# Latent attention scores and output projection as three rounded products instead of one full-precision product

## The diff under test

Queries, keys and attention outputs are each kept as a part rounded to the matmul's rounded type and the remainder; so are the projection's weights. A full-precision product becomes three rounded ones: rounded x rounded, rounded x remainder, remainder x rounded. ScalarE writes the rounded parts, VectorE the remainders. Remainders of six heads' keys lie in the weight ring's slots of the projection, whose loads wait until those heads' scores are done. The first block's scores are computed 256 columns wide instead of 128.

```diff
+        def kn_lo(c):
+            if c < 6:
+                s, _ = wuse("oo", c // 2 % 2, c // 4)
+                return wring_x[:, s, c % 2 * TK:(c % 2 + 1) * TK]
+            base = (23808, 19968)[c - 6]
+            return arena_x[:, base:base + TK]
...
-                            terms = scores(h, t, st_, 0, P)
+                            terms = scores(h, t, st_, 0, first_width)
...
-                        nc.vector.tensor_copy(hT[:, stat + h, t * P:(t + 1) * P], ps[:, s, 0:P]
-                                              ).then_inc(ps_free[s], 1)
+                        take_out(st, h, t, ps[:, s, 0:P]).then_inc(ps_free[s], 1)
+                    dve_more(eng, i)
...
         def mla_scores(h, t, st_, a, b):
-            r = slice((h % 2) * ROPE, (h % 2 + 1) * ROPE)
-            return [(qn[:, h, t * P:(t + 1) * P], kn[:, h, a:b]), (qr[r, h // 2, t * P:(t + 1) * P], krT[r, a:b])]
+            r, m, q = slice((h % 2) * ROPE, (h % 2 + 1) * ROPE), h // 2, slice(t * P, (t + 1) * P)
+            return [(qn_hi[:, h, q], kn_hi[:, h, a:b]), (qn_hi[:, h, q], kn_lo(h)[:, a:b]), (qn_lo[:, h, q], kn_hi[:, h, a:b]),
+                    (qr_hi[r, m, q], kr_hi[r, a:b]), (qr_hi[r, m, q], kr_lo[r, a:b]), (qr_lo[m][r, q], kr_hi[r, a:b])]
+
+        def mla_out_parts(st, h, t, src):
+            hi = o_hi[:, h, t * P:(t + 1) * P]
+            st.then(nc.vector.tensor_copy(hi, src))
+            return nc.vector.tensor_tensor(o_lo[:, h, t * P:(t + 1) * P], src, hi.bitcast(F32), ALU.subtract)
+
+        def act_oohi(act, n, part):
+            s, use = wuse("oo", n % 2, n // 2)
+            act.wait_ge(w_full[s], 16 * (use + 1))
+            a = slice(part * 1024, part * 1024 + 1024)
+            nc.scalar.activation(oohi[n][:, a], wring[:, s, a], ACT.Copy).then_inc(oohi_ready, 1)
+
+        def dve_oolo(dve, n, part):
+            dve.wait_ge(oohi_ready, 2 * n + part + 1)
+            s, _ = wuse("oo", n % 2, n // 2)
+            a = slice(part * 1024, part * 1024 + 1024)
+            nc.vector.tensor_tensor(wring_x[:, s, a], wring[:, s, a], oohi[n][:, a].bitcast(F32), ALU.subtract
+                                    ).then_inc(oolo_ready, 1)
...
+        def pe_oo():
+            for n in range(4):
+                s_w, _ = wuse("oo", n % 2, n // 2)
+                for c in range(2):
+                    s = take("oo", 2 * (n % 2) + c, n // 2)
+                    for prod, (w, h) in enumerate(((oohi[n], o_hi), (oohi[n], o_lo), (wring_x[:, s_w, :], o_hi))):
+                        for k in range(KD):
+                            if c == 0 and prod != 1 and k % 4 == 0:
+                                nc.tensor.wait_ge(oolo_ready if prod else oohi_ready, 2 * n + k // 4 + 1)
+                            for half in range(2):
+                                last = mm(pair(s)[:, half, :], w[:, k * 256 + c * P:k * 256 + (c + 1) * P],
+                                          h[:, k, half * HT:(half + 1) * HT], prod + k == 0, prod == 2 and k == KD - 1)
+                    filled(last, "oo", 2 * (n % 2) + c, n // 2)
...
             for c in range(HC):
                 s = full(act, "kn", c)
-                nc.scalar.activation(kn[:, c, :].rearrange("p (b n) -> p b n", b=2), pair(s, TK // 2), ACT.Copy
-                                     ).then_inc(ps_free[s], 1)
+                nc.scalar.activation(kn_hi[:, c, :].rearrange("p (b n) -> p b n", b=2), pair(s, TK // 2), ACT.Copy
+                                     ).then_inc(qkhi_ready, 1)
...
+            for c in range(HC):
+                dve.wait_ge(qkhi_ready, HC + c + 1)
...
+                s, _ = R.use("kn", c)
+                nc.vector.tensor_tensor(
+                    kn_lo(c).rearrange("p (b n) -> p b n", b=2), pair(s, TK // 2),
+                    kn_hi[:, c, :].bitcast(F32).rearrange("p (b n) -> p b n", b=2), ALU.subtract
+                    ).then_inc(ps_free[s], 1)
...
             att1[0]()
             done(pe, "att1", len(plan_c) - 1)
-            pe_out("oo")
+            pe_oo()
```

More of the change, by code:

```diff
@@ L262, in program @@
         krraw = arena[:, 24192:24192 + T]
+        qn_hi, qn_lo, qr_hi, kn_hi = exact(0, HC, T), fh[1], exact(5120, 4, T), exact(7680, HC, TK)
+        qr_lo = [fh[0][:, 4 + c, :] for c in range(4)]
+        kr_hi, kr_lo = arena_x[:, 22272:22272 + TK], arena_x[:, 23040:23040 + TK]
+        qrope = chunks(15104, 2, T)
+        o_hi, o_lo = fh[1], exact(0, HC, T)
+        oohi = [arena_x[:, base:base + WB] for base in (7680, 9984, 13824, 15872)]
         pC = tmp[:, 0:2 * T].rearrange("p (b t) -> p b t", b=2)
         aC = tmp[:, 2 * T:4 * T].rearrange("p (b t) -> p b t", b=2)
-        qraw = tmp[:, 4 * T:6 * T].rearrange("p (b t) -> p b t", b=2)
+        qraw = chunks(13824, 2, T)
         g_, beta, gcum, glast, eg, ed, el = (dsm[:, i, :, :, :] for i in range(7))
@@ L304, in program @@
             sem(n) for n in ("dhi_ready", "dlo_ready", "lead_ready", "left_ready", "left_pool_ready"))
+        qkhi_ready, rope_lo_ready, oohi_ready, oolo_ready = (
+            sem(n) for n in ("qkhi_ready", "rope_lo_ready", "oohi_ready", "oolo_ready"))
         hlo_ready, fhi_ready, flo_ready = sem("hlo_ready"), sem("fhi_ready"), sem("flo_ready")
@@ L440, in load @@
                 full(sync, pstage, pj, held[2])
+            if stage == "oo" and 2 * turn + j < 3:
+                full(sync, "att1", plan_c.index(("scores", (4 * turn + 2 * j + 1) * NT + NT - 1, 0)))
             if stage == "moe":
@@ L880, in dve_even_in, with attention @@
                 nc.vector.tensor_copy(vB[:, t, :], ps[:, s, 0:512]).then_inc(ps_free[s], 1)
-        def attention(heads, streams, stage, order, scores, values, probs, turned, item_base, stat):
+        def attention(heads, streams, stage, order, scores, values, probs, turned, item_base, first_width, take_out,
+                      act_more=lambda eng, i: None, dve_more=lambda eng, i: None):
             items = attention_items(heads)
@@ L900, in pe @@
                         if t == 0:
-                            terms = scores(h, t, st_, 0, P)
+                            terms = scores(h, t, st_, 0, first_width)
                             for n, (q, k) in enumerate(terms):
-                                last = mm(ps[:, s, 0:P], q, k, n == 0, n == len(terms) - 1)
+                                last = mm(ps[:, s, 0:first_width], q, k, n == 0, n == len(terms) - 1)
                         else:
@@ L970, in act @@
                         nc.scalar.activation(turned(i - 1)[:, 0:w], ps[:, s, 0:w], ACT.Copy).then_inc(ps_free[s], 1)
+                    act_more(eng, i)
             return pe, dve, act
@@ new lines, in diff_out @@
+        def diff_out(st, h, t, src):
+            return nc.vector.tensor_copy(hT[:, H + h, t * P:(t + 1) * P], src)
+        def mla_out_parts(st, h, t, src):
[7 more added lines that the diff above has]
+            nc.scalar.activation(oohi[n][:, a], wring[:, s, a], ACT.Copy).then_inc(oohi_ready, 1)
@@ new lines, in dve_oolo, with act_early_oo @@
+        def dve_oolo(dve, n, part):
[4 more added lines that the diff above has]
+                                    ).then_inc(oolo_ready, 1)
+        def act_early_oo(act, i):
+            if OO_ITEM <= i < OO_ITEM + 4:
+                act_oohi(act, (i - OO_ITEM) // 2, (i - OO_ITEM) % 2)
@@ new lines, in dve_early_oo, with act_late_oo, dve_late_oo @@
+        def dve_early_oo(dve, i):
+            if OO_ITEM < i <= OO_ITEM + 4:
+                dve_oolo(dve, (i - OO_ITEM - 1) // 2, (i - OO_ITEM - 1) % 2)
+        OO_ITEM = 6 * NT + NT - 1
+        def act_late_oo(act):
+            full(act, "att1", len(plan_c) - 1)
+            for n in (2, 3):
+                for part in range(2):
+                    act_oohi(act, n, part)
+        def dve_late_oo(dve):
+            for n in (2, 3):
+                for part in range(2):
+                    dve_oolo(dve, n, part)
@@ L982, in program @@
         att0 = attention(H, 2, "att0", plan_b, diff_scores, lambda h, b: vB[:, b, h * P:(h + 1) * P],
-                         lambda i, s: pB[:, (i % 2) * 2 + s, :], lambda i: aB[:, i % 2, :], 0, H)
+                         lambda i, s: pB[:, (i % 2) * 2 + s, :], lambda i: aB[:, i % 2, :], 0, P, diff_out)
         att1 = attention(HC, 1, "att1", plan_c, mla_scores, lambda h, b: vC[:, b, h * P:(h + 1) * P],
-                         lambda i, s: pC[:, i % 2, :], lambda i: aC[:, i % 2, :], H * NT, 0)
+                         lambda i, s: pC[:, i % 2, :], lambda i: aC[:, i % 2, :], H * NT, 256, mla_out_parts,
@@ L994, in quad @@
+                         act_early_oo, dve_early_oo)
         def quad(ap):
@@ L1673, in act_odd_qkv @@
                 s = full(act, "uqn", c)
-                nc.scalar.activation(qn[:, c, :].rearrange("p (b n) -> p b n", b=2), pair(s), ACT.Copy, scale=scale
-                                     ).then_inc(ps_free[s], 1)
```

(36 more changed lines are left out.)

## The computation

```python
def softmax_attend(q, k, v):
    s = jnp.einsum('bhqd,bhkd->bhqk', q, k).astype(f32) * (q.shape[-1] ** -0.5)
    p = jax.nn.softmax(s, axis=-1)
    return jnp.einsum('bhqk,bhke->bhqe', p, v.astype(f32))

def mla_project(h, w_in, q_norm, kv_norm, w_uq, cos, sin):
    ...
    q = (rmsnorm(cq, q_norm) @ w_uq).reshape(B, L, H_C, NOPE_C + ROPE_C)
    ckv = rmsnorm(ckv, kv_norm)
    if cos is not None:
        q = jnp.concatenate([q[..., :NOPE_C], apply_rope(q[..., NOPE_C:], cos, sin)], axis=-1)
        kr = apply_rope(kr, cos, sin)
    return q.transpose(0, 2, 1, 3), ckv, kr

def mla_keys_values(ckv, kr, w_ukv):
    B, L, _ = ckv.shape
    kv = (ckv @ w_ukv).reshape(B, L, H_C, NOPE_C + V_C)
    k = jnp.concatenate([kv[..., :NOPE_C], jnp.broadcast_to(kr[:, :, None, :], (B, L, H_C, ROPE_C))], axis=-1)
    return k.transpose(0, 2, 1, 3), kv[..., NOPE_C:].transpose(0, 2, 1, 3)

def mla_output(o, w_out):
    B, _, L, _ = o.shape
    return o.transpose(0, 2, 1, 3).reshape(B, L, H_C * V_C).astype(w_out.dtype) @ w_out
```

## Where the time went without the edit

| what | us |
| --- | --- |
| median of three runs (2654.82 to 2658.88) | 2656.54 |
| profiled execution, its own time | 2652.94 |
| span of its trace | 2651.1 |

### Profiler output for the unedited kernel

How to read it: one execution, slowest core, us unless ns; L and a number is a source line. 1 busy time by engine, 2 the same in 40 slices (tenths; PEclk the granted TensorE clock), 3 DMA queues, 4 the chain that set the end, 5 groups by cost and what they waited for, 6 DMA issues and landing times.

```text
span 2651.1 us, 34319 instructions
## 1 busy us (share of the span) xinstructions
PE 2358.5 (89%) x13870; PEld 1983.6 (75%) x13871; DVE 1009.2 (38%) x1457; ACT 867.9 (33%) x1237; POOL 456.8 (17%) x258
## 2 busy tenths in 40 slices
PE   6999987748899999989889999869898888898994
PEld 3777665538767999989866566669797778897883
DVE  2211265455723122142101343133345676634544
ACT  2211234212114111131222232133345666644544
POOL 0000001463002000020000000033214444423311
PEclk8998987759999999999999999969999999999997
DMA  7111102950421122112211000026447788866755
GB/s 286 49 63 49 40 32 90 346 192 24 165 98 64 64 80 80 53 51 77 86 44 50 17 1 1 0 118 228 172 171 259 294 320 315 321 207 222 254 184 167
DMA packets 70074, 353.62 MB, mean 133 GB/s; under 512 B 12112, under 2 KB 17872, under 8 KB 37296
## 3 DMA queue, kind: packets, MB, share of 16 engines
q1 hardware_dynamic: 65200, 337.28, 34.8%
q0 software_dynamic: 4736, 14.26, 1.5%
HBM read 318.06 MB, written 33.46 MB: 133 GB/s over the span
## 4 chain that ended last, share of the span: by engine, by line
PE 62%; issue 16%; POOL 9%; DVE 6%; ACT 4%; DMA 2%; SPq 0%; POOLq 0%; DVEq 0%; ACTq 0%
PE ps L558 59%; POOL wring_x L1845 5%; PE ps L695 1%; PE ps L913 1%; POOL tmp L1069 1%; ACT arena L965 1%; POOL tmp L1067 1%; POOL arena_x L1556 1%; DMA xT<-in_x 1%; DVE tmp L1354 1%; DVE att L935 1%; DVE tmp L1294 1%; DMA wring<-in_w_mod 1%; POOL rows L2028 0%; ACT hT L686 0%
## 5 line engine op out<-in xcount | busy, mean ns | idle before, releaser
L558 PE MATMUL ps<-hT,wring 128*128 128x320 f32 x1472 | 405.7, 438 | 12.3 <-ACT hT L686 10.6
L558 PEld LDWEIGHTS ps<-hT,wring 128*128 128x128 f32 x1472 | 283.4, 193 | 134.7 <-issue 20.2
L1845 POOL TENSOR_TENSOR wring_x<-wring,arena_x 128x2048 fp32r<-128x2048 f32 (+1 forms) x60 | 276.4, 4615 | 495.8 <-ACT arena_x L1839 495.8
L558 PE MATMUL ps<-arena_x,hT_x 128*128 128x256 f32 x2464 | 328.9, 291 | 20.9 <-issue 20.9
L558 PEld LDWEIGHTS ps<-arena_x,hT_x 128*128 128x128 f32 x2464 | 311.2, 196 | 24.5 <-issue 22.4
L1839 ACT ACTIVATE arena_x<-wring 128x2048 fp32r<-128x2048 f32 x153 | 283.3, 1854 | 93.0 <-DMA wring<-in_w_mgu 92.2
L558 PE MATMUL ps<-arena_x 128*128 128x512 f32 (+2 forms) x1144 | 255.8, 378 | 29.1 <-DVE arena_x L2014 13.3
L558 PEld LDWEIGHTS ps<-arena_x 128*128 128x128 f32 x1144 | 205.3, 203 | 60.4 <-issue 25.3
L1845 DVE TENSOR_TENSOR wring_x<-wring,arena_x 128x2048 fp32r<-128x2048 f32 (+1 forms) x90 | 222.8, 2476 | 69.4 <-ACT arena_x L1839 69.4
L558 PE MATMUL ps<-arena 128*128 128x128 f32 (+3 forms) x680 | 174.3, 413 | 7.1 <-ACT arena L965 4.8
L558 PE MATMUL ps<-wring_x,hT_x 128*128 128x256 f32 x1120 | 151.9, 284 | 2.9 <-POOL wring_x L1845 2.9
(11 more groups left out here) (290 smaller groups left out, 2903.7 us busy)
## 6 DMA issues: line engine op xcount, KB each, us to landing
wring<-in_w_mgu SPq DMA_DIRECT2D x105, 1024.0 KB, 5.7
wring<-in_w_mod SPq DMA_DIRECT2D x48, 1024.0 KB, 9.7
wring<-in_w_mdn SPq DMA_DIRECT2D x30, 1024.0 KB, 5.2
wring<-in_w_gu SPq DMA_DIRECT2D x22, 1024.0 KB, 4.8
wring<-in_w_mdn SPq DMA_DIRECT2D x20, 768.0 KB, 4.3
wring<-in_w_ev SPq DMA_DIRECT2D x14, 1024.0 KB, 5.2
rows<-hT SPq DMA_DIRECT2D x1, 12288.0 KB, 34.9
wring<-in_w_dn SPq DMA_DIRECT2D x16, 704.0 KB, 4.2
```

What stands on the lines that cost most here:

```text
L558: return nc.tensor.matmul(out, lhsT, rhs, start=first, stop=last)
L1845: eng.tensor_tensor(wslot_x[s][:, 0:size], wslot[s][:, 0:size], whi[b % 6][:, 0:size].bitcast(F32), ALU.subtract).then_inc(ready, 1)
```

## Timing with the edit

Run time went down by 0.72%.

| what | before | after |
| --- | --- | --- |
| median of six runs, us | 2655.95 | 2640.4 |
| lowest to highest, us | 2654.0 to 2668.91 | 2630.93 to 2641.77 |
| profiled execution, us | 2652.94 | 2640.99 |
| span of its trace, us | 2651.1 | 2639.1 |

The ratio of after to before is 0.9928, with a 95% interval of 0.9904 to 0.9952: the kernel became 0.5 to 1.0% faster. Between the medians lie 15.6 us; the forecast was 11 us.

What follows compares the result with a forecast made beforehand. TensorE was taken to bound both the scores and values loop and the output projection. The terms, -7 (projection) - 4 (loop) + 0.5 (last output), sum to about -11 us: forecast 2645.5 us, range 2638 to 2652.

Steps and rivals of the forecast that it cites:

- What bounds both places: Scores and values loop and output projection: TensorE is the bound, busy 155.70 of 159.40 us and 69.19 of 69.20 us.
- the added copies and subtractions: Before the loop: new remainders cost VectorE some 20 us, hidden because it is idle for 68 us of that stretch.
- The projection, forecast at 7 us gained: Output projection: three rounded products take 0.48 to 0.49 us against 0.54 us, so about 62 us instead of 69.2 us.
- The 0.163 us: Price of one rounded record of 320 columns, from 135.3 us for 832, used for projection and scores.
- The scores, forecast at 4 us gained in the loop: Loop: about 6 us gained on 32 long items, 3 us lost on eight short ones, 1 us of that given back.
- a long item: Scores in the loop: 12 rounded products and four turns take 2.7 us against 2.90 us, 0.2 us gained per item.
- A short item's scores: Loop, eight short items: six products of 256 columns with two turns take 1.2 us, up from 0.80 us.
- the second operation on the last output: End of the loop: the second operation per output shows once, after the last output, about 0.5 us.
- the subtractions of the projection's weights: Weights' parts: first two column blocks made under the loop, the others under the projection, with no cost in the sum.
- The rival: Scores: each rounded product pays the turn, 4.2 us against 2.90, 42 us lost, about 2,690 us; chance of slower 0.06.

## Review

### Why the prediction was right in its direction and too small in its size

The main cause of the measured gain is TensorE time per product. A full-precision product of 320 columns costs 69.2 us / 128 = 0.54 us, three rounded ones cost 56.58 us / 128 = 0.44 us. With the projection alone changed, its stretch took the same 56.58 us, 12.6 us less than before, and the kernel came out at 2644.16 us against 2655.25 us, although its loop took 5.1 us longer in the profile. The scores gave about 11 us more in the loop, of which a fall of TensorE's clock took 7.5 us back in both profiles of the changed kernel. The sum is 12.6 + 10.9 - 7.5 = 16 us, the 15.9 us by which the two stretches shrank in the trace. The medians lie 15.6 us apart, and 18.9 us (2655.25 against 2636.39 us) when the changed kernel was run again.

**What bounds both places** was called TensorE, and it is: both stretches shrank with its records, and the added copies and subtractions did not set the length of the stage ahead of the loop, as forecast (VectorE rose from 18.2 to 38.8 busy us in an unchanged 86.5 us).

**The projection, forecast at 7 us gained, gave 12.6 us. This is the step that failed.** The forecast priced a rounded record of 320 columns at 0.163 us; it takes 56.58 us / 384 = 0.147 us, and over the 384 records this makes about 6 us. The 0.163 us came from the feed-forward layer of the kernel before, as one group's busy time over its count. That layer's other two groups, on its page, and one stretch of it:

```profile
L558 PE MATMUL ps<-hT_x,arena_x 128*128 128x320 f32 x832 | 132.0, 309 | 0.1
L558 PE MATMUL ps<-tmp_x,wring_x 128*128 128x320 f32 x832 | 131.2, 309 | 0.0
```

```profile
843.00:1200.00 357.00, 349.68 (x2351) 347.00 (x2350) 89.81 (x70) 76.44 (x71) 19.38 (x9) 0.99 0.19 69
```

A record lasts 309 ns but the next one starts after 147 ns, so neighbours overlap. A group's busy time counts that overlap whole each time the work passes to another group, and the three kinds of product take turns. The stretch counts it once, 349.68 us / 2351 = 0.149 us. The projection after shows the same: two of its three groups over the loop and projection read

```profile
L576 PE MATMUL ps<-hT_x,arena_x 128*128 128x320 f32 x128 | 20.2, 310 | 0.7 <-DVE arena_x L1009 0.7
L576 PE MATMUL ps<-hT_x,wring_x 128*128 128x320 f32 x128 | 20.1, 309 | 0.0
```

which would make three such groups 60 us in a stretch of 56.58 us. The price was an upper bound and was used as the price.

The Trainium skill says in "FP8 and Floating Point Precision", section "TensorE Precision Notes", that true FP32 takes four passes through the array. This case's trace agrees nearly: 0.54 us against 0.147 us for one rounded product is a factor of 3.7.

**The scores, forecast at 4 us gained in the loop, gave 3.3 us, but out of two misses that cancel.** The mechanism was right: a head's keys stand as 128 plain and 64 rotary rows, each turn between products of 128 and of 64 rows costs 0.19 us, and four such turns stay in each long item (640 keys, against 128 in a short one). So a long item should take 12 x 0.147 + 4 x 0.19 = 2.52 us; it took 2.53 us, against 2.90 us before (forecast 2.7 us, by the same wrong price). A short item's scores take 1.08 us (forecast 1.2 us). A head takes 18.03 us instead of 19.57 us, 12.4 us over eight heads before rounding; its four long items and one short item account for 1.4 of the 1.55 us. From the 12.4 us go 0.3 us for the second operation on the last output (forecast 0.5 us) and about 1.2 us in the last head, where VectorE's chain with the subtractions of the projection's weights holds TensorE up; those were forecast to be free. That leaves 10.9 us, or 10.8 us by the run with the wait moved (159.4 - 147.7 us, less 0.9 us of shorter waiting). The other miss was not thought of: in the profiles of the changed kernel the clock fell to 1.2 GHz some 2.6 us after TensorE had taken up work behind its 1.3 us wait at the loop's start and stayed there for some 17 us, which cost 7.5 us. With that wait moved behind the first scores the clock stayed at 1.00 and the loop took 147.7 us instead of 156.1 us. So it is luck that the loop's 3.3 us lie near the forecast 4 us.

The Trainium skill says in "TensorEngine Tiling (Array Packing)", section "Key Properties", that a change of the tiling mode drains TensorE. The trace agrees with 0.19 to 0.20 us of held-up weight load at each turn of a long item.

**The rival,** that every rounded product in the scores would pay the turn too, is refuted: a long item's scores took 2.53 us and not 4.2 us, and once a turn is past, products of the same shape start 0.15 us apart.

**What is not settled:** why the clock fell in these executions. With the projection alone changed, TensorE issued the instructions of the kernel before and the clock fell all the same, while two profiles of the kernel before show 1.00. The Trainium skill, "TensorE: Matmul & The Clock Gate", section "What's actually happening" in Part 1, says that the watch on TensorE's activity runs free of the kernel's start, so that one kernel can show different numbers of slow matmuls from run to run. By it the fall could be chance; no run here shows that for one and the same program. Three of the four profiles with the fall come from one chip and the second profile of the kernel before from another, so the chip is not excluded either. Nor is it known how many of the timed runs had the fall.

### What to carry to other kernels

Take the price of a pipelined instruction from a stretch that it fills (busy time over count) or from the distance of two starts, not from the busy time of a group that alternates with others. Three rounded products took 18% less than one full-precision product here, where TensorE is the bound and the rounding hides under it. Each change of row count between products cost 0.19 us in either form, so keep products of one shape together. Put a wait for a result behind the work that doesn't need it: here one of 1.3 us stood ahead of a fall of the clock that cost 7.5 us, and the fall was gone with the wait moved, though these runs do not show that the wait is what brings it.

### What was not expected of the hardware

The granted clock fell from 1.00 to 0.50 behind a wait of 1.3 us that followed 86 us of nearly full work, in four of four profiles of kernels with the change or a part of it and that wait, and in none of two of the kernel before with the same wait. It stayed down for some 17 us in the changed kernel, which lost 7.5 us by it, and for some 10 us with the projection alone, which lost 4.75 us.
